# A hybrid HGRN2, Conformer and mixture-of-experts layer on one core: router and expert input from x1 without its norm, the shared expert in the stream of pieces

## The chip, the cores and the metric

The kernel runs on one core of one Trainium2 chip. The time is device microseconds of that core, from the median of several runs; a profiled execution has its own time and, inside it, a span from its first to its last instruction.

## What is computed

One layer is applied to 128 context tokens and 128 latent tokens of width 1024 (T = 256 columns in all). A pre-norm with adaLN modulation feeds a bidirectional gated recurrence and a convolution branch; their merged projection `mix` is added to x. Then follows the part that the change is about, for each of the two token sets with its own modulation:

```python
xf = x + gate1 * mix                                             # x1 in the kernel
h = _rmsnorm(xf, norm2_g) * (1.0 + scale2) + shift2
t = h
scores = sigmoid(t @ w_router)                                   # 64 experts
sel = scores + router_bias                                       # groups: best 4 of 8 groups, then best 8 experts
combine = scores of the chosen / their sum * 2.5
act = silu(t @ Wg_e) * (t @ Wu_e) * combine                      # for each expert e, 256 wide
routed = sum_e act_e @ Wd_e
shared = (silu(t @ Sg) * (t @ Su)) @ Sd
y = _rmsnorm(xf + gate2 * (routed + shared), final_norm_g)
```

The rms factor is a number for each token, the gain `norm2_g * (1 + scale2)` and the shift are numbers for each channel. So h = rms * (gain * x1) + shift, and the router's logits are rms * ((gain * x1) @ w_router) + shift @ w_router.

## The kernel before

**Layout.** Activations are kept with channels on the partitions: `x_t` (later x1) and `h_t` are [128, 8, 256], block k holding channels 128k to 128k + 127 of all 256 tokens. Every engine has its own program in order, and semaphores order the engines against each other. SP issues nearly all transfers, in the order of its program.

**First part.** The weights of the projections come as 2 MB blocks through a ring of four places. At its end TensorE runs `ph0`, `ph1` (projections of the recurrence branch), waits until VectorE has merged the branches (`merged`), and runs `wo0` and `wo1`, each in two quarters; behind each quarter VectorE adds into x_t (L1153) and ScalarE squares it (L849), and TensorE sums the squares (L1669).

**Front of the experts (L1156 to L1316).** x1 is transposed to tokens and stored to DRAM for the end (L854, L544). GpSimd takes the inverse root (L615), TensorE spreads it over the partitions (L1688), VectorE and GpSimd multiply x1 by it (L1164, L662), VectorE applies gain and shift (L1173, 16 instructions) into h_t. The router product is 16 matmuls (L1696). Four banks `hr` take h_t to tokens by transposes (L1676), from which ScalarE copies `h_hi` (rounded) and `h_full`, and GpSimd makes `h_lo`, their difference (L670): the gathers use both. VectorE picks the experts (L1219 to L1241 make `mask`), TensorE counts with a triangular matrix (L1747 to L1753), VectorE makes the positions and the one-hot matrices `sel_p` (L1179), the order of the experts (`e_row`, L1275) and tables for overflow. The shared expert's gate and up products (L1706, weights `w_sg`, a 2 MB transfer of its own) lie on TensorE between these.

**The stream.** There are 26 steps. A step works on one, two, three or four experts (STEPS; widths of tokens 128, 64 or 32 side by side, four experts at a time in steps 3, 7, 10, 14, 18, 21 and 25). Each expert has three pieces of 1 MB: gate_up half 0, gate_up half 1, down. The pieces are numbered in order of use (`CHUNK_NO`) and go around 18 places (`PLACES`, KB offsets in SBUF). Piece n may be loaded only when piece n - 18 was used (`freed`, L549). The first 18 pieces are of six fixed experts and are loaded while the first part ends; places are shared with its buffers. All later ones need `e_row`. On TensorE a step is gate_up (L1821), the last step's results scattered to tokens (`last_results`, L1741), transposes of the activation (L1859), in every second step the gathers for two more steps (L1718), and down (L1868). `shared_down` (L1799, 8 matmuls) is in step 6.

**The end.** SP waits for the last use of places 15, 16 and 17, then reloads gate2 as rows (L585), x1 (L587) and the final gain (L588) into them. VectorE multiplies and adds (L1372, L1377), a norm follows, and the result is stored.

## Time and profile before

| | us |
|---|---|
| Median of 3 runs | 917.65 |
| Lowest and highest | 916.11, 921.73 |
| Profiled execution | 918.28 |
| its span | 916.5 |
| its mean granted TensorE clock | 0.963 |
| TensorE matmul busy in the span | 836.9 (91%) |
| VectorE, ScalarE, GpSimd busy | 362.3, 196.9, 100.2 |
| Moved by DMA | 283.61 MB, mean 309 GB/s |

The engines are PE (TensorE matmul), PEld (its weight loads), DVE (VectorE), ACT (ScalarE), POOL (GpSimd) and SP; SPq is SP's queue of transfers. A matmul in f32 is recorded as two records. L12 is line 12 of the kernel. An idle time in brackets is that of the engine just before the instruction, with what ended it. An engine's high share says little by itself; what counts is which wait ends last in a stretch.

### The profile page before, as it was taken

What the parts mean: (1) busy time and instruction counts of PE and PEld (TensorE: products, weight loads), DVE (VectorE), ACT (ScalarE), POOL (GpSimd) and SP (SyncE); (2) the same over time, 40 slices, a digit from 0 to 9 for tenths busy, and PEclk for the clock granted to TensorE, in tenths of its full rate; (3) what the DMA queues carried; (4) which work ended last, traced back from release to release, by engine and by line L of the source; (5) the groups of instructions that cost most, each with busy time, mean ns of one, the idle gap of its engine ahead of it and who ended that gap; (6) DMA issues with size and microseconds to landing.
All of it is one profiled execution on the core that took longest, in us unless ns stands there. A gap on an engine that the chain in (4) does not pass through costs nothing.

```text
span 916.5 us, 12390 instructions
## 1 busy us (share of the span) xinstructions
PE 836.9 (91%) x5069; PEld 559.6 (61%) x5069; DVE 362.3 (40%) x719; ACT 196.9 (21%) x311; POOL 100.2 (11%) x69
## 2 busy tenths in 40 slices
PE   4699999999899999979999999978999989799983
PEld 2488989669899988868555455434455534245321
DVE  1226899379799541145312212111222122112114
ACT  3124433033354130014111111111112111011001
POOL 1000626105234210012000000000000000000000
PEclk9799999999899999998999999988999999999997
DMA  8978878133225469850799999999999999999994
GB/s 315 387 253 324 318 277 316 34 107 139 92 93 184 138 213 377 317 211 1 276 373 420 414 419 413 419 414 417 419 414 418 420 415 415 419 415 419 417 396 148
DMA packets 79075, 283.61 MB, mean 309 GB/s; under 512 B 5161, under 2 KB 9641, under 8 KB 62633
## 3 DMA queue, kind: packets, MB, share of 16 engines
q1 hardware_dynamic: 78664, 282.05, 79.0%
q8 instruction: 42, 0.69, 0.3%
q10 hardware_dynamic: 352, 0.74, 0.3%
q14 instruction: 17, 0.13, 0.0%
HBM read 279.62 MB, written 3.15 MB: 309 GB/s over the span
## 4 chain that ended last, share of the span: by engine, by line
PE 62%; SPq 19%; DMA 10%; DVE 5%; issue 2%; ACT 0%; POOL 0%; DVEq 0%; POOLq 0%
SPq L566 17%; PE bank L1821 10%; PE bank L1473 9%; PE bank L1868 6%; DMA chunk<-in_w_expert_down 5%; PE bank L1485 5%; PE bank L1493 5%; PE bank L1487 5%; PE bank L1508 3%; PE bank L1718 3%; PE bank L1741 3%; PE bank L1528 3%; DMA ring<-in_w_ada 2%; DMA chunk<-in_w_expert_gate_up 2%; PE bank L1441 2%
## 5 line engine op out<-in xcount | busy, mean ns | idle before, releaser
L1821 PE MATMUL bank<-chunk,xg 128*64 128x512 f32 (+2 forms) x1024 | 201.6, 622 | 21.4 <-DMA chunk<-in_w_expert_gate_up 21.0
L1821 PEld LDWEIGHTS bank<-chunk,xg 128*64 128x64 f32 (+2 forms) x1024 | 63.6, 130 | 154.7 <-issue 138.5
L1868 PE MATMUL bank<-chunk,act_t 128*64 128x512 f32 (+2 forms) x512 | 105.2, 647 | 9.2 <-DMA chunk<-in_w_expert_down 9.1
L1323 DVE SCALAR_TENSOR_TENSOR act_r<-bank,w_slot,sil 128x256 f32<-128x256 f32 x26 | 12.6, 483 | 192.4 <-ACT sil L883 192.4
L615 POOL TENSOR_TENSOR small<-small 128x4 f32<-128x4 f32 (+2 forms) x9 | 10.3, 1139 | 589.1 <-DVE small L1381 484.2
L1335 DVE TENSOR_TENSOR y_lo<-bank,y_hi 128x512 fp32r<-128x512 f32 x52 | 35.9, 691 | 83.4 <-ACT y_hi L896 83.4
L1868 PEld LDWEIGHTS bank<-chunk,act_t 128*64 128x64 f32 (+2 forms) x512 | 31.5, 134 | 61.1 <-issue 60.3
L896 ACT ACTIVATE y_hi<-bank 128x512 fp32r<-128x512 f32 x52 | 31.1, 597 | 112.2 <-PE bank L1868 112.2
L883 ACT ACTIVATE sil<-bank 128x256 f32<-128x256 f32 x26 | 10.0, 385 | 207.9 <-PE bank L1821 207.9
L1718 PE MATMUL bank<-sel_p,h_hi 128*128 128x256 f32 x208 | 52.8, 294 | 0.9 <-DVE act_s L1279 0.9
L1007 DVE SCALAR_TENSOR_TENSOR conv<-upad,dw,conv 128x256 f32<-128x256 f32 x120 | 52.6, 510 | 0.0
L1718 PE MATMUL bank<-sel_p,h_lo 128*128 128x256 f32 x208 | 50.7, 282 | 0.0
L1741 PE MATMUL bank<-y_hi,sel_t 128*128 128x512 f32 x104 | 44.8, 431 | 2.1 <-DVE small L1363 2.1
L979 DVE TENSOR_TENSOR w_lo<-ring,w_hi 128x1024 fp32r<-128x1024 f32 x28 | 33.8, 1248 | 29.8 <-ACT w_hi L723 29.8
L1741 PE MATMUL bank<-y_lo,sel_t 128*128 128x512 f32 x104 | 40.9, 393 | 0.0
L1293 DVE COPY xg<-bank 128x512 f32<-128x512 f32 x26 | 18.0, 692 | 57.7 <-PE bank L1718 57.7
L1718 PEld LDWEIGHTS bank<-sel_p,h_hi 128*128 128x128 f32 x208 | 39.4, 189 | 1.6 <-DVE act_s L1279 1.1
L1718 PEld LDWEIGHTS bank<-sel_p,h_lo 128*128 128x128 f32 x208 | 39.5, 190 | 0.0
L1528 PE MATMUL bank<-qk,k_mix 128*128 128x128 f32 x224 | 31.4, 297 | 5.2 <-issue 4.7
L1741 PEld LDWEIGHTS bank<-y_hi,sel_t 128*128 128x128 f32 x104 | 19.5, 187 | 24.7 <-issue 18.2
L1528 PEld LDWEIGHTS bank<-qk,k_mix 128*128 128x128 f32 x224 | 29.7, 202 | 6.8 <-issue 6.0
L1485 PE MATMUL bank<-h_hi,w_hi 128*128 128x256 f32 x224 | 32.1, 286 | 1.1 <-DVE w_lo L979 1.1
(269 smaller groups left out, 1290.7 us busy)
## 6 DMA issues: line engine op xcount, KB each, us to landing
chunk<-in_w_expert_gate_up SPq DMA_DIRECT2D x128, 1024.0 KB, 21.4
chunk<-in_w_expert_down SPq DMA_DIRECT2D x64, 1024.0 KB, 23.0
ring<-in_w_in SPq DMA_DIRECT2D x16, 2048.0 KB, 10.6
ring<-in_w_ada SPq DMA_DIRECT2D x12, 2048.0 KB, 14.1
ring<-in_w_proj_hgrn SPq DMA_DIRECT2D x2, 2048.0 KB, 7.9
ring<-in_w_out SPq DMA_DIRECT2D x2, 2048.0 KB, 13.6
ring<-in_w_proj_conv SPq DMA_DIRECT2D x1, 2048.0 KB, 7.9
w_sg<-in_w_shared_gate_up SPq DMA_DIRECT2D x1, 2048.0 KB, 10.0
```

What stands on the lines that cost most here:

```text
L566: sp.dma_start(dst, src).then_inc(s_chunk[place], 16)
L1007: ins = V.scalar_tensor_tensor(dst, src, tap, dst, ALU.mult, ALU.add)
L1335: V.tensor_tensor(y_lo[h][:, :], bank[(3 - b, 2 + b)[h]][:, :], y_hi[h][:, :].bitcast(F32), ALU.subtract).then_inc(y_ready, 1)
L1473: ins = mm(b[:, c * T:(c + 1) * T], w[:, k, col:col + P], rhs[:, k, :], start=(k == 0), stop=(k == kk - 1))
L1485: mm(out, part_hi(n, q)[:, k, :], h1_hi[:, k, :], start=(k == 0), stop=False)
L1487: mm(out, part_lo(n, q)[:, k, :], h1_hi[:, k, :], start=False, stop=False)
L1493: ins = mm(out, part_hi(n, q)[:, k, :], (h1_lo if n < apart else h1_rest)[:, k, :], start=False, stop=(k == KD - 1))
L1528: ins = mm(out, k_mix[:, at_ * P:(at_ + 1) * P], query_mix(level, at_), start=True, stop=True)
L1718: ins = mm(bank[part % 2][:, c * 2 * P:(c + 1) * 2 * P], src[:, s, k, :], sel_p[:, s, :], start=(n == 0), stop=(n == 3))
L1741: ins = mm(y_acc[s][h][:, :], sel_t[b][:, s * P:(s + 1) * P], part[h][:, :], start=(first and part is y_hi), stop=(last and part is y_lo))
L1821: ins = mm(bank[2 + b][row:row + width, :], xg[:, k, c:c + width], w[:, k % 4, :], start=(k == 0), stop=(k == KD - 1))
L1868: ins = mm(out[row:row + width, :], act_t[:, c, row:row + width], w[:, c, h * 512:(h + 1) * 512], start=(c == 0), stop=(c == 1))
```

## The change

h_t now first holds gain * x1, without rms and shift. VectorE writes it behind each quarter of wo. The router product (`router`, by blocks k, into two banks) is made from it, partly ahead of the last sum of squares; VectorE makes the logits from it with rms as a scalar and the row `b_row` = shift @ w_router (two new small product groups ahead of wo0). The four `hr` banks become products: a diagonal of 1/rms times the row of shifts (`shift_row`, loaded back from the stored `mod_rows`, which now hold shift2 and gate2), plus gain * x1 by the identity. ScalarE writes h_hi with rms as its scale, and VectorE writes h_lo (`h_rest`) in the same way; h_full and GpSimd's part are gone. x1's transposes are split around this, and its store to DRAM is ahead of piece 17. In the routing VectorE treats both token sets in one instruction where it had two.

The shared expert moves into the stream: its gate and up weights are pieces 60 and 61 in front of step 8, its down weights a piece in front of step 11, 195 pieces in all. The gate product runs in step 8, the up product in step 10, both from h_t, which VectorE completes in steps 2 to 5 (`shared_input`), and shared_down in step 11. The order of the places changes, and at the end SP waits for the last use of places 13 to 17.

The diff's core:

```diff
-SHARED_STEP = 6
+SHARED_GATE, SHARED_UP, SHARED_DOWN = 8, 10, 11
 CHUNK_NO = {}
 for n_step, n_items in enumerate(ITEMS_OF):
-    if n_step == SHARED_STEP:
-        CHUNK_NO["shared"] = len(CHUNK_NO)
+    if n_step == SHARED_GATE:
+        CHUNK_NO["shared gate and up", 0] = len(CHUNK_NO)
+        CHUNK_NO["shared gate and up", 1] = len(CHUNK_NO)
+    if n_step == SHARED_DOWN:
+        CHUNK_NO["shared down"] = len(CHUNK_NO)
     for n_part in range(3):
         for n_item in range(n_items):
             CHUNK_NO[n_step, n_part, n_item] = len(CHUNK_NO)
...
-PLACES = [152, 112, 120, 80, 88, 0, 8, 144, 16, 24, 72, 32, 40, 48, 56, 160, 168, 64]
-AFTER_SHARED = (15, 16)
+PLACES = [152, 160, 168, 112, 120, 80, 88, 0, 8, 144, 16, 24, 72, 32, 40, 48, 56, 64]
 EXTRA_PLACES = 12
+FINAL_PLACES = (13, 14, 15, 16, 17)
...
             sp.wait_ge(g2_evac, 1)
-            sp.dma_start(A["gate2"], g2_cols[:, :]).then_inc(s_g2_kept, 16)
-            sp.dma_start(w_sg[:, :, :], cols(A["w_shared_gate_up"][0], 0)).then_inc(s_sg, 16)
+            sp.dma_start(A["mod_rows"], mod_cols[:, :]).then_inc(s_g2_kept, 16)
...
+            def mod_row(m, s):
+                return A["mod_rows"].rearrange("(k s) (m c) -> s m k c", s=NS, m=2)[s:s + 1, m].broadcast_to([P, KD, P])
...
+                if number == 3:
                     sp.wait_ge(o_ready, 4)
-                if number == 4:
+                    sp.wait_ge(s_g2_kept, 16)
+                    for s in range(NS):
+                        sp.dma_start(shift_row[:, s, :].rearrange("p (k c) -> p k c", k=KD), mod_row(0, s)).then_inc(s_shift, 16)
+                if number == 6:
...
+                if number == 17:
+                    sp.wait_ge(t1_evac, 4)
+                    sp.dma_start(A["x1"].rearrange("s p d -> p s d"), x1_out[:, :, :]).then_inc(s_x1_kept, 16)
+                    sp.wait_ge(s_x1_kept, 16)
                 load_fixed(number)
-            evacuated(sp, "t1", 3)
-            sp.dma_start(A["x1"].rearrange("s p d -> p s d"), x1_out[:, :, :]).then_inc(s_x1_kept, 16)
-            filled(sp, "su")
-            for number in AFTER_SHARED:
-                load_fixed(number)
             def freed(number):
-                if CHUNK_AT[number] == "shared":
+                if CHUNK_AT[number][0] == "shared gate and up":
+                    sp.wait_ge(su_ready, 1)
+                    return
+                if CHUNK_AT[number] == "shared down":
...
+                if step == SHARED_GATE:
+                    for half in range(2):
+                        number = CHUNK_NO["shared gate and up", half]
+                        freed(number - NCHUNK)
+                        sp.dma_start(gu_tile(place_of(number)), cols(A["w_shared_gate_up"][0], 0)[:, 4 * half:4 * half + 4, :]).then_inc(s_chunk[place_of(number)], 16)
...
-            for number in (max(n for n in CHUNK_AT if place_of(n) == at_) for at_ in (15, 16, 17)):
+            for number in (max(n for n in CHUNK_AT if place_of(n) == at_) for at_ in FINAL_PLACES):
                 freed(number)
             sp.wait_ge(s_g2_kept, 16)
             for s in range(NS):
-                sp.dma_start(g2row[:, s, :].rearrange("p (k c) -> p k c", k=KD), A["gate2"].rearrange("(k s) c -> s k c", s=NS)[s:s + 1].broadcast_to([P, KD, P])).then_inc(s_g2_back, 16)
+                sp.dma_start(g2row[:, s, :].rearrange("p (k c) -> p k c", k=KD), mod_row(1, s)).then_inc(s_g2_back, 16)
...
-            pool.wait_ge(inv2_done, 1)
-            for j in (2, 3):
-                nc.gpsimd.tensor_tensor(h_t[:, 2 * j:2 * j + 2, :], x_t[:, 2 * j:2 * j + 2, :], inv2[:, :].unsqueeze(1).broadcast_to([P, 2, T]), ALU.mult).then_inc(x1n_done, 1)
-            for j in range(4):
-                evacuated(pool, "hr", j)
-                if j == 0:
-                    pool.wait_ge(s_x1_kept, 16)
-                s, hf = j // 2, j % 2
-                ps = slice(64 * hf, 64 * hf + 64)
-                nc.gpsimd.tensor_tensor(h_lo[:, s, :, ps], h_full[:, s, :, ps], h_hi[:, s, :, ps].bitcast(F32), ALU.subtract).then_inc(hr_lo, 1)
...
+            act.wait_ge(lg_done, 1)
+            nc.scalar.activation(score.rearrange("p s e -> p (s e)"), logits, ACT.Sigmoid).then_inc(lg_sig, 1)
...
-                nc.scalar.activation(h_hi[:, s, :, ps].rearrange("t k p -> t p k"), src, ACT.Copy)
-                nc.scalar.activation(h_full[:, s, :, ps].rearrange("t k p -> t p k"), src, ACT.Copy).then_inc(act_evac, 1)
-            filled(act, "sg", 0)
-            nc.scalar.activation(sil_s[:, :, :].rearrange("p c t -> p (c t)"), fill_bank("sg")[:, :], ACT.Silu).then_inc(act_evac, 1)
+                nc.scalar.activation(h_hi[:, s, :, ps].rearrange("t k p -> t p k"), src, ACT.Copy, scale=rms2[:, s:s + 1]).then_inc(h_hi_done, 1)
+            x1_by_token(2)
+            x1_by_token(3)
...
+                if n == SHARED_GATE:
+                    act.wait_ge(sg_ready, 1)
+                    nc.scalar.activation(sil_s[:, :, :].rearrange("p c t -> p (c t)"), bank[1][:, :], ACT.Silu).then_inc(sg_done, 1)
...
+                evacuated(dve, *key)
+                for kk in range(2):
+                    for s in range(NS):
+                        k = 2 * j + kk
+                        ins = V.tensor_scalar(h_t[:, k, s * P:(s + 1) * P], x_t[:, k, s * P:(s + 1) * P], gain2[:, 2 * k + s:2 * k + s + 1], None, ALU.mult)
+                ins.then_inc(g_done, 1)
...
+            dve.wait_ge(lg_ready, 1)
+            dve.wait_ge(brow_done, 1)
...
+                ins = V.scalar_tensor_tensor(logits[:, s * NE:(s + 1) * NE], bank[6 + s][:, 0:NE], rms2[:, s:s + 1], b_row[:, s * NE:(s + 1) * NE], ALU.mult, ALU.add)
+            ins.then_inc(lg_done, 1)
...
+            own.step(V.tensor_tensor(inv_rms2, ms2, rms2, ALU.mult))
+            for s in range(NS):
+                V.tensor_scalar(diag_inv[:, s * P:(s + 1) * P], ident, inv_rms2[:, s:s + 1], None, ALU.mult).then_inc(diag_inv_done, 1)
...
+            def h_rest(j):
+                dve.wait_ge(h_hi_done, j + 1)
+                s, hf = j // 2, j % 2
+                src = fill_bank("hr", j)[:, :].rearrange("t (p k) -> t p k", k=KD)
+                ps = slice(64 * hf, 64 * hf + 64)
+                V.scalar_tensor_tensor(h_lo[:, s, :, ps].rearrange("t k p -> t p k"), src, rms2[:, s:s + 1], h_hi[:, s, :, ps].rearrange("t k p -> t p k").bitcast(F32), ALU.mult, ALU.subtract).then_inc(dve_evac, 1)
...
+            own.step(V.copy_predicated(selm.rearrange("p s (g j) -> p (s g) j", g=8), gmask.rearrange("p s g -> p (s g)").unsqueeze(2).broadcast_to([P, 16, 8]).bitcast(U32),
+                                       sel.rearrange("p s (g j) -> p (s g) j", g=8)))
...
+            filled(dve, "hr", 3)
+            h_rest(0)
+            h_rest(1)
             dve.wait_ge(lg_mask, 1)
+            dve.wait_ge(cnt_ready, 1)
+            own.step(V.scalar_tensor_tensor(posm, bank[5][:, 0:NS * NE].rearrange("p (s e) -> p s e", s=NS), 1.0, mask, ALU.add, ALU.mult))
+            own.step(V.tensor_scalar(pos_f[:, :, :], posm[:, :, FIRST_FIXED:NE], 1.0, None, ALU.subtract))
+            dve.wait_ge(s_cstx, 16)
+            one_hots(0)
+            h_rest(2)
+            h_rest(3)
             own.step(V.tensor_tensor(comb, score, mask, ALU.mult))
...
+            def shared_input(j):
+                if j == 0:
+                    dve.wait_ge(inv2_done, 1)
+                pair = h_t[:, 2 * j:2 * j + 2, :]
+                own.step(V.tensor_tensor(pair, pair, inv2[:, :].unsqueeze(1).broadcast_to([P, 2, T]), ALU.mult))
+                for kk in range(2):
+                    for s in range(NS):
+                        k = 2 * j + kk
+                        hh = h_t[:, k, s * P:(s + 1) * P]
+                        ins = V.tensor_scalar(hh, hh, mod_v[:, M_SH2 + k, s:s + 1], None, ALU.add)
+                ins.then_inc(h2_done, 1)
...
+            pe.wait_ge(s_wr, 16)
+            for k in range(KD):
+                ins = mm(bank[6][0:NE, 0:NS], w_r[:, k, :], mod_v[:, M_SH2 + k, :], start=(k == 0), stop=(k == KD - 1))
+            ins.then_inc(bcol_ready, 1)
             project("ph1", o_t)
...
+            pe.wait_ge(bcol_done, 1)
+            for s in range(NS):
+                ins = mm(bank[6][:, s * NE:(s + 1) * NE], b_col[:, s:s + 1].broadcast_to([NE, P]), consts[0:NE, C_ID:C_ID + NE], start=True, stop=True)
+            ins.then_inc(brow_ready, 1)
...
+            def router(k):
+                if k % 2 == 0:
+                    pe.wait_ge(g_done, k // 2 + 1)
+                for s in range(NS):
+                    ins = mm(bank[6 + s][:, 0:NE], h_t[:, k, s * P:(s + 1) * P], w_r[:, k, :], start=(k == 0), stop=(k == KD - 1))
+                return ins
...
+            def gained_to_tokens(j):
                 s, hf = j // 2, j % 2
-                b = open_fill(name, j)
+                b = open_fill("hr", j)
+                pe.wait_ge(diag_inv_done, s + 1)
+                mm(b[:, :], diag_inv[:, s * P:(s + 1) * P], shift_row[:, s, hf * 512:(hf + 1) * 512], start=True, stop=False)
                 for i in range(4):
-                    ins = nc.tensor.transpose(b[:, i * P:(i + 1) * P], src[:, 4 * hf + i, s * P:(s + 1) * P], ident)
+                    ins = mm(b[:, i * P:(i + 1) * P], h_t[:, 4 * hf + i, s * P:(s + 1) * P], ident, start=False, stop=(i == 3))
...
+            pe.wait_ge(brow_done, 1)
+            for k in range(6):
+                router(k)
             sum_squares(3)
-            for j in range(1, 4):
-                to_tokens("t1", x_t, j)
-            pe.wait_ge(diag2_done, 2)
-            mm(bank[5][:, 0:T], ones[:, :], diag2[:, :], start=True, stop=True).then_inc(spread2, 1)
-            pe.wait_ge(s_wr, 16)
-            pe.wait_ge(ms2_done, 2)
-            for s in range(NS):
...
+            def shared_up(name, n):
+                pe.wait_ge(h2_done, 4)
+                pe.wait_ge(gbk_evac, n)
+                for half in range(2):
+                    number = CHUNK_NO["shared gate and up", half]
+                    pe.wait_ge(s_chunk[place_of(number)], 16 * (number // NCHUNK) + 16)
+                for c in range(2):
+                    col = (0 if name == "gate" else FF) + c * P
+                    for k in range(KD):
+                        w = gu_tile(place_of(CHUNK_NO["shared gate and up", k // 4]))
+                        ins = mm(bank[1][:, c * T:(c + 1) * T], w[:, k % 4, col:col + P], h_t[:, k, :], start=(k == 0), stop=(k == KD - 1))
+                ins.then_inc(sg_ready if name == "gate" else su_ready, 1)
...
-            shared_up("su", 0)
-            shared_up("su", 1)
             pe.wait_ge(built, 1)
-            pe.wait_ge(hr_lo, 4)
-            evacuated(pe, "sg")
+            evacuated(pe, "hr", 3)
             gather(0)
+            gather(1)
             pe.wait_ge(hot_done, 1)
             mm(bank[4][0:1, 256:256 + RANKED], consts[0:NE, C_ECOL:C_ECOL + 1], hot[0:NE, 0:RANKED], start=True, stop=True).then_inc(order_ready, 1)
-            evacuated(pe, "su")
-            gather(1)
             pe.wait_ge(ga_evac, 1)
             gather(2)
             pe.wait_ge(nx_done, 1)
...
             turn(0, weights_of(0))
+            pe.wait_ge(diag2_done, 2)
+            mm(bank[7][:, 0:T], ones[:, :], diag2[:, :], start=True, stop=True).then_inc(spread2, 1)
...
+                if n == SHARED_GATE:
+                    shared_up("gate", n)
+                if n == SHARED_UP:
+                    shared_up("up", n)
                 gate_up(n)
                 if n == 1:
                     pe.wait_ge(items_done, 2)
-                if n == SHARED_STEP:
+                    pe.wait_ge(inv2_done, 1)
+                if n == SHARED_DOWN:
                     shared_down()
                 if n:
```

## Rows read from the trace of the kernel before

**Rows 1.** The page: GB/s moved in 40 equal slices of the span

```profile
GB/s 315 387 253 324 318 277 316 34 107 139 92 93 184 138 213 377 317 211 1 276 373 420 414 419 413 419 414 417 419 414 418 420 415 415 419 415 419 417 396 148
```

**Rows 2.** By stretches: window, PE, PEld, DVE, ACT, POOL busy, PEclk, DMA share, GB/s

```profile
700.00:800.00 100.00, 90.78 (x515) 45.38 (x513) 21.62 (x55) 14.98 (x29) 0.00 (x0) 0.97 1.02 417
```

**Rows 3.** The chain of waits in time, 535 us to the end: start, us, what

```profile
542.02 7.07 PE bank L1799 x16
...
572.69 3.61 PE bank L1821 x16
...
601.22 22.43 DMA chunk<-in_w_expert_down
...
870.98 24.98 DMA chunk<-in_w_expert_down
...
896.21 5.29 PE bank L1868 x32
```

**Rows 4.** TensorE in order of time, 380 to 460: start, us, line, tiles, [idle]

```profile
398.80 1.84 PE L1669 MATMUL bank<-ones,tmp 128*128 128x1 f32 x16
...
401.79 1.51 PE L1676 MATMUL bank<-consts,x_t 128*128 128x128 f32 x12
...
409.17 7.52 PE L1696 MATMUL bank<-w_r,h_t 128*128 128x64 f32 x32 [4.93 <-DVE h_t L1173]
...
419.67 7.14 PE L1706 MATMUL bank<-h_t,w_sg 128*128 128x256 f32 x32 [0.42 <-ACT h_full L868]
...
441.99 3.65 PE L1821 MATMUL bank<-chunk,xg 128*64 128x512 f32 x16 [0.38 <-issue]
```

**Rows 5.** Busy time by stretches, the router product; PEclk is the third last column

```profile
408.00:412.00 4.00, 2.83 (x12) 2.73 (x12) 4.00 (x16) 0.00 (x0) 0.17 (x1) 0.50 0.94 352
```

**Rows 6.** VectorE in order of time, 400 to 442: norm, routing, copies

```profile
407.08 5.02 DVE L1173 TENSOR_SCALAR h_t<-h_t,small,mod 128x128 f32<-128x128 f32 x16
...
417.03 0.36 DVE L1219 TENSOR_TENSOR rt<-rt,b_router 128x64 f32<-128x64 f32 x2 [4.45 <-ACT rt L860]
...
425.18 1.23 DVE L1241 TENSOR_TENSOR rt<-rt 128x128 f32<-128x128 f32 x1
426.44 0.29 DVE L1243 TENSOR_TENSOR rt<-rt 128x128 f32<-128x128 f32 x1
...
441.09 0.69 DVE L1293 COPY xg<-bank 128x512 f32<-128x512 f32 x1 [1.98 <-PE bank L1718]
```

**Rows 7.** GpSimd in order of time: the last of four subtractions in L670

```profile
424.99 1.26 POOL L670 TENSOR_TENSOR h_lo<-h_full,h_hi 128x512 fp32r<-128x512 f32 x1 [0.52 <-ACT h_full L868]
```

**Rows 8.** VectorE in order of time: 512 elements, a stride of eight

```profile
251.45 1.20 DVE L1080 TENSOR_TENSOR fg<-fg 128x512 f32<-128x512 f32 x1
```

**Rows 9.** TensorE in order of time: waits for pieces in steps 10 and 18

```profile
603.61 3.64 PE L1821 MATMUL bank<-chunk,xg 128*32 128x512 f32 x32 [0.21 <-DMA chunk<-in_w_expert_gate_up]
...
623.89 1.94 PE L1868 MATMUL bank<-chunk,act_t 128*32 128x512 f32 x8 [2.59 <-DMA chunk<-in_w_expert_down]
...
753.33 3.29 PE L1868 MATMUL bank<-chunk,act_t 128*32 128x512 f32 x16 [3.80 <-DMA chunk<-in_w_expert_down]
```

**Rows 10.** DMA issues: tiles, count, KB each, us to landing

```profile
chunk<-in_w_expert_gate_up SPq DMA_DIRECT2D x128, 1024.0 KB, 21.4
...
chunk<-in_w_expert_gate_up SPq DMA_DIRECT2D x1, 1024.0 KB, 5.4
...
ring<-in_w_proj_hgrn SPq DMA_DIRECT2D x1, 2048.0 KB, 7.8
...
s<-in_state_hgrn SPq DMA_DIRECT2D x1, 0.5 KB, 10.8
```

**Rows 11.** VectorE in order of time: the residual at the end

```profile
906.23 1.23 DVE L1377 TENSOR_TENSOR fin<-fin,x 128x1024 f32<-128x1024 f32 x1
```

**Rows 12.** The page, costliest groups: busy us, mean ns, idle before, releaser

```profile
L1821 PE MATMUL bank<-chunk,xg 128*64 128x512 f32 (+2 forms) x1024 | 201.6, 622 | 21.4 <-DMA chunk<-in_w_expert_gate_up 21.0
...
L1868 PE MATMUL bank<-chunk,act_t 128*64 128x512 f32 (+2 forms) x512 | 105.2, 647 | 9.2 <-DMA chunk<-in_w_expert_down 9.1
```

More of the change, by code:

```diff
@@ L242, in build @@
         rms2 = sm(154, 2)
+        inv_rms2 = sm(164, 2)
+        b_col = small[0:NE, 166:168]
         ssqf = sm(156, 2)
@@ L569, in _ @@
             for step in range(FIXED_STEPS, NSTEPS):
-                if step == SHARED_STEP:
-                    number = CHUNK_NO["shared"]
+                if step == SHARED_GATE:
[3 more added lines that the diff above has]
+                        sp.dma_start(gu_tile(place_of(number)), cols(A["w_shared_gate_up"][0], 0)[:, 4 * half:4 * half + 4, :]).then_inc(s_chunk[place_of(number)], 16)
+                if step == SHARED_DOWN:
+                    number = CHUNK_NO["shared down"]
                     freed(number - NCHUNK)
@@ L1239, in _ @@
[L1239 to L1240 removed]
+                own.mark(V.max(best[:, s, :], selm[:, s, :]))
+            own.wait()
+            for s in range(NS):
+                own.mark(V.match_replace(rep[:, s, :], best[:, s, :], selm[:, s, :], BIG))
+            own.wait()
             V.tensor_tensor(mask, rep, selm, ALU.not_equal).then_inc(lg_mask, 1)
+            filled(dve, "hr", 3)
@@ L1247, in _ @@
                 own.mark(V.tensor_scalar(comb[:, s, :], comb[:, s, :], wrec[:, s:s + 1], ROUTED_SCALE, ALU.mult, ALU.mult))
-            dve.wait_ge(cnt_ready, 1)
-            for s in range(NS):
-                own.mark(V.scalar_tensor_tensor(posm[:, s, :], bank[5][:, s * NE:(s + 1) * NE], 1.0, mask[:, s, :], ALU.add, ALU.mult))
-            own.wait()
-            for s in range(NS):
-                own.mark(V.tensor_scalar(pos_f[:, s, :], posm[:, s, FIRST_FIXED:NE], 1.0, None, ALU.subtract))
-            own.wait()
-            dve.wait_ge(s_cstx, 16)
-            one_hots(0)
             own.mark(V.scalar_tensor_tensor(key_row[0:NE, :], bank[5][0:NE, 192:192 + NE], 64.0, consts[0:NE, C_KEY:C_KEY + NE], ALU.mult, ALU.add))
@@ L1791, in shared_down @@
             def shared_down():
-                number = CHUNK_NO["shared"]
+                number = CHUNK_NO["shared down"]
+                pe.wait_ge(act_s_done, 1)
                 pe.wait_ge(s_chunk[place_of(number)], 16 * (number // NCHUNK) + 16)
```

185 lines of the change are left out of this document (91 added, 94 removed), and 2 rows, old and new, of the table number.

## Prediction

> **What bounds the kernel.** I read the page's forty slices first [rows 1]: from about 480 us to the end the DMA moves some 417 GB/s, and earlier it comes and goes. The table by stretches says the same and puts TensorE beside it [rows 2]: between 700 and 800 us the sixteen DMA engines are busy without a break (share 1.02) while TensorE is busy nine tenths. So the second half is paced by the stream of 1 MB pieces (64 experts x 3, plus shared down). The chain of waits gives two landings in that stretch [rows 3]: the last piece of step 10 (number 84, from 0) lands at 601.22 + 22.43 = 623.65, the last of all (number 192) at 870.98 + 24.98 = 895.96. That is 272.31 / 108 = 2.52 us a piece. What starts this stream is the front: piece 18 goes into a place that is free only when the first gate_up half of step 0 is done, 3.65 us behind 441.99 [rows 4]. The time is therefore the start of gate_up(0), plus the pieces at 2.52, plus holes in the stream, plus the tail behind 895.96.
>
> **The front, gain about 13.4.** Before, from 400.64 (three of the four sums of squares done) TensorE goes through x1 transposes, an idle wait of 4.9 us for the norm, router, hr transposes, shared gate, counts, shared up, gather; after, it has almost no gap. I add up the new order from rows.
> - New small products for the router's shift, 16 records in front of wo0, as the one-column ones of L1669 (0.11 each) [rows 4]: +1.7. The row product and its copy lie in TensorE's wait for `merged`, in which VectorE has two instructions to do. Mod rows: one more transpose, 0.1, left out. Sums 1 and 2 end at 402.3.
> - Router: 7.52 us at a granted clock of 0.50, the lower of the two levels, 1.2 GHz; TensorE had stood idle 4.9 us before it fell [rows 4, 5]. At the upper level, 2.4 GHz, half: 3.76. Six of eight blocks 2.8 (405.1), the late sum 0.9 (406.0), the last two 0.9 (406.9).
> - VectorE has scaled x_t by the gain by then (four of 0.31, as L1173 [rows 6], behind each quarter of wo1: 1.25). Logits 0.4, inverse rms and two diagonals 0.7: 408.1.
> - Routing on VectorE took 417.03 to 426.41, 9.4 us [rows 6]. Four instructions of it, of which one is shown, stand at 0.8 to 1.2 us where their like take 0.2 to 0.3, one being L1241 beside L1243, and they end as the four GpSimd subtractions (L670) end [rows 6, 7]. These go: -3.3. Merging the two token halves drops eleven instructions of 0.2 to 0.3 against 0.07 more for each wider one: about -1.2. Left: 5.0, the mask at 413.1, no longer the last wait.
> - The four hr banks are now products instead of transposes: 512 columns of the diagonal times shift plus four of 128 columns, twice the 0.88 of an L1799 product (16 records, 7.07 us) [rows 3]: 1.77 each, 7.1 from 408.0 to 415.1. x1 transposes 2 and 3, 0.5 each (L1676) [rows 4]: 416.1; counts 1.2: 417.3. ScalarE's copies into h_hi, half as many as before, keep pace.
> - VectorE makes h_lo: nearest is a 512-element instruction with far strides, 1.20 us [rows 8]; the bound below is the 0.7 of a plain 512-element eviction, above it 1.5, a quarter more for the PSUM source. I take 1.2, since the writes step by 512 bytes. Two from 415.1 to 417.5, positions and one-hots 1.5, two more: 421.4. Only then may gather(0) run; it ran at 435.1.
> - Behind that, with the durations that VectorE's instructions have between 426.4 and 441.8 (the first and the last of some thirty in [rows 6]), weights 1.3, order 1.1, overflow 1.35, e_row 0.2, diag2 0.5, xg copy 0.7, gather(3) 1.0, copy 0.7, spread 0.4 are now serial on VectorE and TensorE: gate_up(0) at 428.6 against 441.99. Gain 13.4, bounds 12 and 15.
>
> SP: it now waits for the mod row store behind three pieces already issued, which keep the DMA busy 7.5 us; shift rows cost less transfer than w_sg, which is gone. The x1 store and piece 17 must land before the ranked loads: the store is issued near 418 and has until 432.3, when the first place comes free; two transfers of 6 us fit. VectorE's four shared_input blocks (2.4 us each, L1164 and L1173) lie beside a gate_up of 7 us.
>
> **What it puts into the stream, +5.0.** Shared gate and up are pieces 60 and 61, in place of a transfer that had idle DMA around it. 2 x 2.52 = 5.0 on the bound.
>
> **The hole, +7.9.** Pieces 60 and 61 come for step 8 and are given back only when `su_ready` comes, in step 10; piece 78 needs 60's place and SP issues in order, so nothing passes it. When is su_ready? Step 8 started at 572.69 [rows 3]; take off 13.4 and the 7.07 of shared_down, which moves from step 6 to 11: 552.2. Shared gate 7.14 (L1706, 32 records [rows 4]): 559.4. Steps 8 and 9 took 603.61 - 0.21 - 572.69 = 30.7 [rows 9]: 590.1. Shared up 7.14: 597.2. An undisturbed stream would have landed piece 78 at 623.65 - 6 x 2.52 - 13.4 = 595.1, so the queue is drained. A single piece issued into an idle DMA lands 5.4 to 6.0 us later (5.4 in [rows 10]): 602.9. Hole 7.8 to 8, bounds 5 (TensorE 3 faster) and 11. The stream, being the bound up to 890, doesn't give it back.
> The Trainium skill, "DMA: Bandwidth & Descriptors", in the section on where the fixed cost goes and its formula, has about 2.0 us plus bytes over 436 GB/s for a transfer, 4.4 us for 1 MB; the row says 5.4. By the page the hole would be an estimated 6.9 and the time 1 us less.
>
> After the hole, is TensorE in the way? Step 10 is data-starved (its down waited 2.6 us before [rows 9]), so it follows the stream; shared_down then puts it about 3 us later than before through steps 11 to 17, while the stream is 13.4 - 5.0 - 7.9 = 0.5 earlier. Step 18 waited 3.8 us for data [rows 9], which takes this up. Pieces land 21 us after issue in the median [rows 10], so places come back in time.
>
> **The tail, +4.5.** SP waits for the last use of places 13 to 17 before it reloads gate2, x1 and final gain. Before, those were pieces 177 to 179 (places 15 to 17), and the reloads flowed behind the last pieces. Now there are 195, the last two lie in places 13 and 14, and the wait ends with the last down of all, at 896.21 + 5.29 = 901.5 in old time [rows 3]. Price from there: two g2row transfers, 1 MB in 512-byte runs, then x1, 1 MB. A like transfer (s0, same size and runs) landed 10.8 after issue, and the 2 MB issued 0.6 before it landed at 7.8 [rows 10], so the runs cost 3.6 us where whole rows cost 2.5. First transfer 2.9 (5.4 less 2.5) + 3.6 + 2.5 for x1 = 9.1 with 0.1 for the issue. VectorE needed x1 at 906.23 [rows 11], 4.7 after 901.5. So the tail grows by 4.4, say 4.5; bounds 2 (latency shared) and 8. gate2 (needed at +3.4, there at +6.6) hides under x1; final gain lands before its use.
>
> **Sum.** Profiled execution 918.28 (span 916.5 plus 1.8 around it). 918.28 - 13.4 + 5.0 + 7.9 + 4.5 = 922.3. The median shown is 0.6 below that execution: 921.7.
>
> **Rivals.**
> 1. The places come back in time: no hole, 913.8. For it: the median issue-to-landing of 21.4 us [rows 10] says that much is in flight. Against: SP can't issue past 78, and its drain point is 2 us before su_ready. 12%.
> 2. The reloads cost nothing at the end, if x1 is needed later than I think: 917.2. With 1 as well: 909.3. 8% and 4%.
> 3. Slower by a mechanism of its own: TensorE is granted the low level during the hr products, as in 408 to 412 [rows 5]. Then they last 14.2, all of it ahead of h_lo: +7.1, 928.8. It decides if TensorE stands idle some 4 us before them; I find no gap over 1 us. 8%.
> 4. TensorE becomes a second bound behind step 11, as it waits only 21.4 + 9.2 us for data in all of the stream [rows 12] and gets 14.3 more: places late, a second hole of some 5: 926.7. It decides if step 18 finds its data waiting by more than 4 us. 8%.
> The forecast has 60%, with 917 to 926 of its own.
>
> **How the numbers follow.** About 1%, 9 us, is what a measurement here can tell: faster means under 908.5, slower over 926.8. Faster needs rivals 1 and 2 and a little more: 0.05. Slower: rival 3, half of rival 4, and the upper edge of the forecast where hole and tail are both long: 0.17. Same: 0.78. The range must take in rival 1 and most of 3: 911 to 929.
>
> **What would show it.** gate_up's first row near 428.6, no idle of TensorE between 400 and 420, clock 1.00 there; VectorE's L1241-like row at 0.3; SP waiting for TensorE's shared up near 590 to 597, and a stretch of 7 to 8 us with a DMA share near 0.3; share 1.02 after it; g2row issued behind the last down and VectorE's residual waiting for x1. Wrong would be a stream that never drains there, or a front gain under 10.

## The result, and the profile after

| | before | after |
|---|---|---|
| median (us) | 916.88 of 4 runs (914.49 to 921.73) | 926.50 of 4 runs (924.89 to 928.16) |
| profiled execution / its span | 918.28 / 916.5 | 928.06 / 926.2 |
| mean granted clock of TensorE in it | 0.963 | 0.959 |

The ratio is 1.0098, interval 1.005 to 1.0147: about 1% slower, just under the bound that the prediction set for a difference (926.8). The forecast was 921.7 in 911 to 929; 926.5 lies in that range, but outside the 917 to 926 that the forecast had for its own case. The spans differ by 9.7 us. All four terms of the prediction are there with the sign foretold; three have another size. Front and tail are read in the traces, and the pieces are counted at the stream's pace. The hole's cost is what the last landing leaves over: 895.96 less the front's 11.34 plus 5.04 for the pieces would have been 889.66, and it came at 898.41. So it is arithmetic, and no check, that the four add up to the difference of the spans; that TensorE's wait and not something else makes the 8.75 is shown below and by run 2.

| term | predicted | from the traces |
|---|---|---|
| front: start of gate_up(0) | -13.4 | 441.99 to 430.65: -11.3 |
| two more pieces | +5.0 | +5.0 (2 at the pace of 2.52) |
| hole before piece 78 | +7.9 | +8.75 (what is left over) |
| tail, from the start of the last down | +4.5 | 20.3 to 27.5: +7.2 |
| sum | +4.0 | +9.65 (spans: +9.7) |

**The front.** TensorE after the change, in order of time (start, us, line, tiles, [idle before]):

```profile
400.76 2.92 PE L1732 MATMUL bank<-w_r,h_t 128*128 128x64 f32 x24
403.48 1.81 PE L1724 MATMUL bank<-ones,tmp 128*128 128x1 f32 x8
405.15 1.95 PE L1732 MATMUL bank<-w_r,h_t 128*128 128x64 f32 x8
406.89 1.92 PE L1753 MATMUL bank<-consts,x_t 128*128 128x128 f32 x8
408.60 1.86 PE L1740 MATMUL bank<-shift_row,diag_inv 128*128 128x512 f32 x2
...
416.44 1.04 PE L1753 MATMUL bank<-consts,x_t 128*128 128x128 f32 x8
...
418.28 0.42 PE L1829 MATMUL bank<-rt,ones 128*64 128x64 f32 x4
422.23 0.55 PE L1793 MATMUL bank<-sel_p,h_hi 128*128 128x256 f32 x1 [3.52 <-DVE h_lo L1242]
...
430.65 3.65 PE L1901 MATMUL bank<-chunk,xg 128*64 128x512 f32 x16
```

The router takes 4.9 us in two parts instead of 7.52 [rows 4], and the x1 transposes and the hr products follow it without a gap. The first gather waits for VectorE's h_lo, as foretold. VectorE's routing, first and last row:

```profile
408.17 0.28 DVE L1246 TENSOR_TENSOR rt<-rt,b_router 128x128 f32<-128x128 f32 x1
...
412.88 0.29 DVE L1269 TENSOR_TENSOR rt<-rt 128x128 f32<-128x128 f32 x1
...
416.64 2.13 DVE L1242 SCALAR_TENSOR_TENSOR h_lo<-bank,small,h_hi 128x512 fp32r<-128x512 f32 x2 [3.47 <-PE bank L1742]
```

The mask is done at 413.17, 5.0 us after the routing starts (9.4 in [rows 6]). The row that stood at 1.23 is at 0.29, and h_lo costs 1.07 each. The clock, in stretches of 5 us (window, PE, PEld, DVE, ACT, POOL busy, PEclk, DMA share, GB/s):

```profile
400.00:405.00 5.00, 5.00 (x41) 5.00 (x40) 1.74 (x12) 0.63 (x1) 0.00 (x0) 0.85 0.94 334
405.00:410.00 5.00, 5.00 (x20) 4.27 (x20) 2.89 (x26) 1.48 (x3) 0.70 (x1) 0.50 0.21 85
410.00:415.00 5.00, 5.00 (x30) 3.63 (x29) 2.90 (x14) 2.41 (x3) 0.00 (x0) 0.97 0.01 3
415.00:420.00 5.00, 3.70 (x32) 3.13 (x30) 3.24 (x6) 3.22 (x4) 0.00 (x0) 1.00 0.06 24
420.00:425.00 5.00, 2.77 (x13) 2.81 (x14) 4.67 (x19) 0.60 (x1) 0.00 (x0) 0.55 0.55 193
```

It falls twice. The first time it is down to 0.73 between 403 and 404 and to 0.50 from 404 to 410, and TensorE shows no idle time in the records from 370.4 on. The second time is between 420 and 421, where it had been idle since 418.7. The prediction had 1.00 throughout.

**The stream.** The page's slices (compare [rows 1]):

```profile
GB/s 318 387 275 316 325 279 272 76 105 93 92 147 128 174 232 385 317 91 158 386 397 417 418 409 416 228 417 417 420 414 417 419 414 418 415 418 418 418 290 160
```

In the second half one slice of 23 us stands at 228 among neighbours at 417. In finer stretches of the same kernel:

```profile
588.00:592.00 4.00, 4.00 (x24) 1.66 (x21) 2.23 (x7) 0.60 (x1) 0.00 (x0) 1.00 0.66 272
592.00:596.00 4.00, 4.00 (x20) 3.36 (x19) 0.69 (x1) 0.60 (x1) 0.00 (x0) 1.00 0.00 0
596.00:600.00 4.00, 4.00 (x24) 2.93 (x26) 0.58 (x1) 0.00 (x0) 0.00 (x0) 1.00 0.00 0
600.00:604.00 4.00, 2.95 (x28) 0.65 (x20) 0.10 (x1) 0.00 (x0) 0.00 (x0) 1.00 0.88 291
620.00:700.00 80.00, 77.58 (x391) 40.51 (x390) 17.00 (x43) 11.82 (x23) 0.00 (x0) 1.00 1.02 417
700.00:800.00 100.00, 93.78 (x528) 47.73 (x526) 22.09 (x56) 15.37 (x30) 0.00 (x0) 0.98 1.02 417
```

The idle parts of the first four, 1.36 + 4 + 4 + 0.48, make 9.8 us without a transfer, and the share of 1.02 that follows shows that nothing of it is given back. By the landings, piece 77 came at 592.6 and piece 78 at 604.6, 12.0 apart, where a piece takes 2.5 in the unbroken stream: 9.5 more. What ended it stands in the chain of waits (start, us, what):

```profile
588.69 3.58 PE bank L1948 x16
592.27 7.12 PE bank L1785 x32
599.41 0.04 SPq L585
...
876.03 22.39 DMA chunk<-in_w_expert_down
898.41 0.25 issue
898.66 5.21 PE bank L1948 x32
...
904.97 10.23 DMA x<-x_kept
915.25 0.04 issue
915.29 1.23 DVE fin L1423
```

L1785 is shared up. It ends at 599.39 (foretold 597.2), and only then does SP issue again; it had waited 27.1 us for it. Piece 78 is issued at 599.55. The DMA issues of that stretch (tiles, count, KB, us to landing):

```profile
chunk<-in_w_expert_gate_up SPq DMA_DIRECT2D x1, 1024.0 KB, 5.1
```

The last piece lands at 898.41 instead of 895.96 [rows 3].

**The tail.** The same chain goes over the last down and then over a transfer of 10.23 us, the reload of x1, where before VectorE's residual ran at 906.23 without waiting [rows 11]. SP's issues and VectorE's waits:

```profile
903.92 1.00 SPq L609 DMA_DIRECT2D g2row<-mod_rows_kept  x2
904.97 1.84 SPq L611 DMA_DIRECT2D x<-x_kept  x1
...
912.73 1.28 DVE L1418 TENSOR_TENSOR fin<-g2row,bank 128x512 f32<-128x512 f32 x2 [6.98 <-DMA g2row<-mod_rows_kept]
915.29 1.23 DVE L1423 TENSOR_TENSOR fin<-fin,x 128x1024 f32<-128x1024 f32 x1 [1.28 <-DMA x<-x_kept]
```

The reloads are issued 0.05 us behind the last down. x1 lands at 915.2, 11.3 us after that down, where 9.1 was forecast.

### The profile page after: what moved, and what is told of

It reads as the page before. It is cut to its first block, busy times and chain, and to the rows that moved or that the text cites. A ratio compares the mean times of both kernels' runs of the same rounds, so it can differ in the third digit from the quotient of the medians.

```text
span 926.2 us, 12507 instructions
## 1 busy us (share of the span) xinstructions
PE 841.5 (91%) x5114; PEld 563.8 (61%) x5114; DVE 364.9 (39%) x738; ACT 194.7 (21%) x309; POOL 91.6 (10%) x63
## 4 chain that ended last, share of the span: by engine, by line
PE 66%; SPq 18%; DMA 8%; DVE 5%; issue 2%; POOL 0%; ACT 0%; DVEq 0%; POOLq 0%
SPq L585 15%; PE bank L1901 12%; PE bank L1519 9%; PE bank L1948 6%; PE bank L1531 5%; PE bank L1539 5%; PE bank L1533 5%; PE bank L1793 4%; PE bank L1816 3%; PE bank L1554 3%; PE bank L1574 2%; DMA chunk<-in_w_expert_down 2%; DMA ring<-in_w_ada 2%; DMA chunk<-in_w_expert_gate_up 2%; PE bank L1487 2%
## 5 line engine op out<-in xcount | busy, mean ns | idle before, releaser
L1901 PE MATMUL bank<-chunk,xg 128*64 128x512 f32 (+2 forms) x1024 | 203.6, 631 | 27.5 <-DMA chunk<-in_w_expert_gate_up 27.5
L1948 PE MATMUL bank<-chunk,act_t 128*64 128x512 f32 (+2 forms) x512 | 100.8, 610 | 4.5 <-DMA chunk<-in_w_expert_down 4.4
L639 POOL TENSOR_TENSOR small<-small 128x4 f32<-128x4 f32 (+2 forms) x9 | 10.2, 1138 | 622.5 <-DVE small L1427 513.2
## 6 DMA issues: line engine op xcount, KB each, us to landing
chunk<-in_w_expert_gate_up SPq DMA_DIRECT2D x128, 1024.0 KB, 20.7
```

Of the source, the lines that this page charges most:

```text
L1901: ins = mm(bank[2 + b][row:row + width, :], xg[:, k, c:c + width], w[:, k % 4, :], start=(k == 0), stop=(k == KD - 1))
L1948: ins = mm(out[row:row + width, :], act_t[:, c, row:row + width], w[:, c, h * 512:(h + 1) * 512], start=(c == 0), stop=(c == 1))
```

## The experiments

Two theories stood against each other. The first is the prediction's: hole and tail are two waits of SP on places that are given back late, each removable without touching the bytes. The second: the change fails because TensorE, with 14.3 us more work in the stream, has become a second bound, so that holes filled in one place come up in another. Runs 8, 9 and 10 below ask about the front. The median of the kernel before, run on the same chip beside them, is given with each.

**1. The tail alone.** Final tiles moved off places 13 and 14:

```diff
-FINAL_PLACES = (13, 14, 15, 16, 17)
+FINAL_PLACES = (15, 16, 17)
...
-        fin = at("fin", 48, [P, NS, D])
+        fin = at("fin", 32, [P, NS, D])
...
-        x1 = at("x1", 32, [P, NS, D])
+        x1 = at("x1", 48, [P, NS, D])
```

(`fin_sq` goes to 40 and `fin_g` to 56.)

> The changed kernel with its last reloads put into places whose last piece is used early: x1 at 48 and the final gain at 56 (places 15 and 16), fin and its squares at 32 and 40 (places 13 and 14), so that the wait at the end is for places 15 to 17 again. Theory (the tail was lengthened by the wait for the last down): the 7.2 us by which its tail is longer than before (27.5 against 20.3 behind the start of the last down) go, 926.5 to 919.3. Rival (x1 and gate2 are not what the end waits for, the cost lies in the stream): under 1 us.

Measured: 922.22 (before 917.62), ratio 1.0045, interval 1.003 to 1.0061. SP in order of time:

```profile
868.55 12.89 SPq L585 DMA_DIRECT2D chunk<-in_w_expert_down  x3
881.64 14.29 SPq L609 DMA_DIRECT2D g2row<-mod_rows_kept  x2
895.97 3.66 SPq L611 DMA_DIRECT2D x<-x_kept  x1
```

The reloads now flow behind the last pieces. From the start of the last down to the end of the span it is 900.11 to 920.8, 20.7 us, as before the change (20.3), and 6.8 less than in the changed kernel. The spans differ by only 5.4, as in this execution the last piece landed 1.5 us later (899.86), 1.1 of which is there at gate_up(0) already. The median fell by 4.3 against the changed kernel's 926.50 (4.9 against run 5), where 7.2 was expected. By the ratios to the kernel before, it is 4.9 against the first runs of the changed kernel and 5.6 against run 5, with intervals of 3 to 5 us. So the trace shows the wait gone and gives its price as 6.8; the time confirms the gain but not its full size, and where the rest went isn't shown.

**2. The hole alone.** Shared up one step earlier:

```diff
-SHARED_GATE, SHARED_UP, SHARED_DOWN = 8, 10, 11
+SHARED_GATE, SHARED_UP, SHARED_DOWN = 8, 9, 11
...
                 pe.wait_ge(gbk_evac, n)
+                if name == "up":
+                    pe.wait_ge(sg_done, 1)
```

> The changed kernel with the shared up product one step earlier, in step 9 instead of 10; TensorE does the same work. Theory (the DMA ran dry for 9.8 us because pieces 60 and 61 hold their places until step 10): su_ready comes about 17 us earlier, the queue never drains there, 926.5 to 916.7. Rival (the 14.3 us of shared products on TensorE are what delays the stream, wherever they lie): the time stays within 1 us of 926.5.

Measured: 916.47 (before 917.62), ratio 1.0, interval 0.9978 to 1.0021. That is 10.0 us under the changed kernel. Stretches where the hole was:

```profile
588.00:592.00 4.00, 4.00 (x20) 2.25 (x17) 0.48 (x1) 0.38 (x1) 0.00 (x0) 1.00 1.02 422
592.00:596.00 4.00, 4.00 (x36) 3.96 (x35) 0.77 (x2) 1.58 (x3) 0.00 (x0) 1.00 1.02 418
596.00:600.00 4.00, 4.00 (x25) 1.46 (x26) 2.16 (x7) 0.60 (x1) 0.00 (x0) 1.00 1.02 426
```

TensorE does the same work, the stream never stops, and the last piece lands at 889.05 instead of 898.41, though gate_up(0) started 0.5 later here. The hole comes back whole, as expected (916.7), and nothing took its place.

**3. Both.**

> Both edits together, tail places and up product in step 9. Theory: the two terms add, 926.5 - 7.2 - 9.8 = 909.5, faster than the kernel before by 7. Rival: with the hole gone TensorE, with 14.3 us more to do, becomes the bound behind step 10, and 4 to 8 of the 9.8 come back as other holes: 914 to 918.

Measured: 911.04 (before 917.62), ratio 0.993, interval 0.9916 to 0.9943. This is faster than before: the front's gain remains and pays for the two pieces. The two repairs about add up: 4.3 and 10.0 alone, 15.5 together, where 17.0 was expected. The profiled execution is the fastest of the five (909.27), with a front in which the clock stayed at 1.00 until 420 (below), so its rows are kinder than the median.

**4. A quarter of the bytes of the two shared pieces, in the kernel of 3.** The kernel loads one row block of four of each, so its shared expert is computed from incomplete weights.

```diff
-                        sp.dma_start(gu_tile(place_of(number)), cols(A["w_shared_gate_up"][0], 0)[:, 4 * half:4 * half + 4, :])
+                        sp.dma_start(gu_tile(place_of(number))[:, 0:1, :], cols(A["w_shared_gate_up"][0], 0)[:, 4 * half:4 * half + 1, :])
```

> As the run with both edits, but of the two shared gate and up pieces only a quarter of the bytes is loaded (the shared expert's result is then wrong, all else is computed). Theory (the stream is the bound, so two pieces cost 5.0 us wherever they lie in it): 1.5 pieces less is 3.8 us less than the run with both edits. Rival (TensorE paces this stretch, bytes are free there): no difference, under 1 us.

Measured: 906.99 (before 917.62), ratio 0.9872, interval 0.9853 to 0.9891. 1.5 MB less gives 4.05 us against 2 x 0.75 x 2.52 = 3.8.

**5. The changed kernel once more,** as the reference of the later runs: 927.10 (before 916.78), ratio 1.0106, interval 1.0079 to 1.0133. gate_up(0) at 430.69, shared up at 592.32, the reload of x1 10.89 us.

> The changed kernel once more, unaltered, as the reference for the next runs of this call. Every theory: 924 to 928.

**6. The edit of 4 in the changed kernel,** shared expert again from incomplete weights. Are pieces and hole two independent terms, as the sum had them?

> The changed kernel with only a quarter of the bytes of pieces 60 and 61 (the shared expert's result is then wrong, all else is computed). Theory: once the stream runs dry in front of piece 78, its restart is set by su_ready, which is TensorE's, so all bytes ahead of it are free; the hole grows by what the bytes give back, the time stays within 1 us of the changed kernel. Rival (the terms of the prediction's sum add up each by itself): 1.5 pieces less, -3.8.

Measured: 927.80 (922.64 to 931.83), ratio 1.0113, with 927.10 for the unaltered one beside it. The 3.8 us are worth nothing here; the times spread too much to say it alone, but the trace shows why. Its stretches:

```profile
584.00:588.00 4.00, 4.00 (x36) 3.95 (x36) 1.29 (x2) 1.20 (x2) 0.00 (x0) 1.00 0.45 186
588.00:592.00 4.00, 4.00 (x19) 1.43 (x18) 1.64 (x7) 1.04 (x2) 0.00 (x0) 1.00 0.02 4
592.00:596.00 4.00, 4.00 (x20) 3.54 (x19) 0.69 (x1) 0.15 (x1) 0.00 (x0) 1.00 0.00 0
596.00:600.00 4.00, 4.00 (x29) 2.50 (x31) 0.69 (x1) 0.00 (x0) 0.00 (x0) 1.00 0.16 25
```

The pieces ahead of number 78 are through sooner (piece 77 at 587.3, in run 5 at 592.3), piece 78 lands at 603.8 (604.5), and the hole is about 14 us instead of 9.8. It ends when shared up ends (591.44 + 7.17), and that is set by TensorE.

**7. Less TensorE work, in the kernel of 3.** Shared gate and up over two of eight blocks of the contraction, some 10.7 us of TensorE less; the shared expert's result is incomplete.

```diff
-                    for k in range(KD):
+                    for k in (0, KD - 1):
```

> The run with both edits, but the shared gate and up products use two of their eight blocks of channels, 10.7 us less on TensorE (the shared expert's result is then wrong, all else is computed). Theory (the stream is the bound of that kernel): within 1 us of 911.0. Rival (TensorE, with 14.3 us more to do, has become a second bound, which is why both edits gave 15.5 and not 17): 1.5 to 4 us less.

Measured: 912.34 (905.94 to 917.65; before 916.78), ratio 0.9939, interval 0.9914 to 0.9964, with 911.04 for the kernel of 3. There is no gain in the median, though the times spread more than the others, and in the profiled execution the front was slow (gate_up(0) at 432.77, against 427.95 in the kernel of 3). From there to the end of the span it took 479.0 us, against 479.5. By the two intervals a gain of over 2 us is unlikely. A second bound would have returned several of the 10.7; together with run 2 that theory is out, save for a remainder of 1 or 2 us. TensorE's slack did shrink, though: the down of step 18, which waited 3.80 us for its piece before the change [rows 9], waited 0.51 in the changed kernel.

**8. The cause of the 9.4 us of routing.** In the kernel before, GpSimd's four subtractions are held until the mask is done:

```diff
                 evacuated(pool, "hr", j)
                 if j == 0:
+                    pool.wait_ge(lg_mask, 1)
                     pool.wait_ge(s_x1_kept, 16)
```

> The kernel before, with GpSimd's four subtractions (h_lo) held back until the mask is made; every instruction stays. Theory (they held up four of VectorE's routing instructions, 3.3 us of 9.4): the stretch from the first add of the routing to the end of the mask falls to 6.1 us, and the time stays, as TensorE's counts wait for the shared gate product. Rival (these instructions are slow by their own form, as a short operand broadcast): the stretch stays at 9.4.

Measured: 916.13 (before 917.48), ratio 0.9986; VectorE in order of time:

```profile
415.48 0.36 DVE L1220 TENSOR_TENSOR rt<-rt,b_router 128x64 f32<-128x64 f32 x2 [4.45 <-ACT rt L861]
...
421.38 0.29 DVE L1242 TENSOR_TENSOR rt<-rt 128x128 f32<-128x128 f32 x1
...
422.56 1.85 DVE L1248 TENSOR_SCALAR rt<-rt 128x64 f32<-128x64 f32 x2
```

The routing takes 6.2 us instead of 9.4: the 3.3 us that the prediction laid to GpSimd's L670 [rows 6, 7] are its doing, within 0.1. Held back, they fall on other rows (L1248, two in 1.85), and the time stays. The Trainium skill, "SBUF — State Buffer", in the section on who interferes with whom, says that a VectorE instruction with two SBUF inputs contends with a GpSimd instruction that reads SBUF. The row at 0.29 instead of 1.23, which has two, agrees; L1248 has only one and was slowed too, so that sentence doesn't cover all of it.

**9. The wait ahead of the gather, in the kernel of 3.** `shift_row` gets a place of its own and piece 16 is loaded behind the hr products, so that VectorE can make h_lo(0) to (2) before the counts:

```diff
-PLACES = [152, 160, 168, 112, 120, 80, 88, 0, 8, 144, 16, 24, 72, 32, 40, 48, 56, 64]
+PLACES = [152, 160, 168, 120, 80, 88, 0, 8, 144, 16, 24, 72, 32, 40, 48, 56, 112, 64]
...
-        shift_row = at("shift_row", 128, [P, NS, D])
+        shift_row = at("shift_row", 112, [P, NS, D])
...
+                if number == 16:
+                    filled(sp, "hr", 3)
...
-            filled(dve, "hr", 3)
             h_rest(0)
             h_rest(1)
+            h_rest(2)
...
             one_hots(0)
-            h_rest(2)
             h_rest(3)
```

(The waits for places move with their numbers, and the final tiles that lay there move too.)

> The run with both edits, and the shift rows in a place of their own (KB 112, whose piece, now number 16, is loaded behind the hr products), so that VectorE makes the first three parts of h_lo while TensorE still works on hr; only the last is left behind the counts. Theory (the front's end is VectorE's h_lo, two parts of 1.1 us behind the counts, and TensorE's idle time of 3.5 us there): gather(0) 1.5 to 2.2 us earlier, TensorE's clock perhaps kept, time 911.0 - 2 = 909. Rival (the front's end is not felt, as the stream's first steps are paced elsewhere): no difference.

Measured: 909.26 (before 916.78), ratio 0.9911, interval 0.9882 to 0.9939. The idle time before the gather fell from 3.52 to 2.54:

```profile
419.54 0.55 PE L1796 MATMUL bank<-sel_p,h_hi 128*128 128x256 f32 x1 [2.54 <-DVE h_lo L1244]
```

From the last sums of squares to the gather it is 19.4 us instead of 20.35 in the kernel of 3, both with the clock at 1.00 until 418. But the clock fell all the same, to 0.67 between 418 and 420 and to 0.50 between 420 and 424, gate_up(0) came at 428.32 (427.95 in the kernel of 3), and the intervals of the two ratios overlap. Whether it gains is open.

**10. The same with TensorE kept busy.** Twelve products of the identity, which nobody reads, between the counts and gather(0):

```diff
+            for _ in range(12):
+                mm(bank[4][:, 0:P], ident, ident, start=True, stop=True)
             pe.wait_ge(built, 1)
```

> The run with the shift rows in their own place, plus twelve 128x128 products of the identity between the counts and gather(0), where TensorE stood idle for 2.5 us (they change nothing of the result; 2.6 us at the upper level). Theory (the idle time let the granted clock fall to 0.50, at which the first three gathers then ran, 3.5 us for two instead of 1.9): clock stays at 1.00 from 416 to 430, gate_up(0) 1.5 to 2 us earlier, time 909.3 - 1.7 = 907.6. Rival (the clock is lost for another reason, or the later front is VectorE's chain anyway): gate_up(0) moves by under 0.5.

Measured: 907.62 (904.87 to 914.94; before 917.48), ratio 0.9896, interval 0.9856 to 0.9937, the lowest median of all whole kernels. TensorE and its clock:

```profile
418.23 2.94 PE L1835 MATMUL bank<-consts 128*128 128x128 f32 x24
420.93 0.36 PE L1796 MATMUL bank<-sel_p,h_hi 128*128 128x256 f32 x1
...
420.00:422.00 2.00, 2.00 (x20) 2.00 (x19) 1.90 (x8) 0.00 (x0) 0.00 (x0) 1.00 1.02 414
422.00:424.00 2.00, 2.00 (x18) 1.76 (x17) 1.75 (x15) 0.60 (x1) 0.00 (x0) 1.00 0.55 225
```

The clock stays at 1.00; the sixteen products of the first two gathers take 2.15 us instead of the 3.75 of run 9, and from gather(0) to gate_up(0) it is 6.7 us (420.93 to 427.59) instead of 8.8. That is a mechanism shown. gate_up(0) itself came only 0.7 earlier than in run 9, where 1.5 to 2 was expected, as in this execution the router part ran at the low level again. The effect on the time, 1.6 us against run 9, is inside the intervals.

## Why the prediction came out as it did

**What bounds the kernel: right.** A stream at 2.52 us a piece, started by gate_up(0), with holes and a tail. Once the stream has run dry, its end follows from shared up alone: it ends at 599.4, the next landing is 5.2 later, 116 more pieces at 2.52 make 896.9; read, 898.41. Of the 1.5 between them 0.6 is one step, piece 79, which landed 3.2 behind piece 78.

**The front, 13.4: direction and parts right, 2.1 too much.** The 11.3 lie outside the recorded bounds of 12 and 15. Routing took the 5.0 forecast. The h_lo copies (1.07 for 1.2) were cheaper. What failed is "clock 1.00 there". The low level up to 410 stretched the second router part to 1.95, the x1 transposes to 1.92 and the first hr products to 1.86; these took 1.08, 1.04 and 1.10 in the kernel of 3 at clock 1.00. That is 2.5 us; as other rows came out 1.7 cheaper, gather(0) was late by 0.8 only (422.23 for 421.4). From there to gate_up(0) it took 8.4 us, not 7.2: the first two gathers at the low level cost 1.6 more (run 10). The prediction's own sum has the gather wait from 417.3 to 421.4, but it didn't see that the wait itself costs clock, and among its signs it named no idle time of TensorE up to 420, which doesn't fit that sum. Rival 3 had this mechanism, tied to an idle stretch in front and to all the hr products; it came for one bank of four, and without an idle stretch.

**The hole, 7.9: right in place and cause, 0.85 too little.** su_ready came at 599.4 for 597.2, which is the 2.1 that the front was late. The landing took 5.2 from there, a little less than the 5.4 to 6.0 forecast, and the DMA share in the hole was 0.00, not near 0.3 as the sign had it. An undisturbed piece 78 would have landed at 592.6 + 2.5 = 595.1, just as forecast, but by luck: the front was 2.1 late, and the stream made up 2.0 of it ahead of the hole (piece 77 landed 13.3 earlier than in the kernel before, gate_up(0) ran 11.3 earlier). Half of that is piece 18, which landed 5.1 after its issue instead of 6.0; the other half came with the first pieces after it. The gap of 9.5, less the 2.0 ahead of it, plus 1.3 by which the 116 pieces behind it took longer than as many before the change, make the 8.8. Of the 1.3 the step to piece 79 is 0.6; other single steps of 3 us and more instead of 2.5 stand in all the traces, at different pieces, and their cause isn't shown. By the Trainium skill, "DMA: Bandwidth & Descriptors", in its fixed-cost formula, which is fitted to transfers issued by GpSimd, 1 MB alone takes 4.4; the two lone pieces of this trace, issued by SP, took 5.1 each, so the row (5.4) was the better guide.

**Two terms that aren't independent: not seen.** The sum added 5.0 for the pieces and 7.9 for the hole. But bytes ahead of a hole that TensorE ends are free: without them the hole is longer (run 6: 14 us, time unchanged), and only without the hole do they cost their 4 us (run 4). The 5.0 belongs to the place where the stream would have been, so their sum was still right. It matters for repairs: removing bytes helped nothing until the hole was gone.

**The tail, 4.5: right in cause, 2.7 too little.** The mis-sized term is the g2row pair: 3.6 us for its 1 MB, worked out from a load that flowed behind 2 MB of another [rows 10]. In the trace the two land 5.7 and 8.4 us after issue and x1 10.2 us after its own, 2.5 behind the second of the pair. From the first issue to the second landing it is 8.8, and with the prediction's 2.9 for the latency the pair takes an estimated 5.9. The same stretch took 9.5 in run 5, 8.5 in run 6 and 8.7 in run 2. The row that the 3.6 came from lists s0 with 0.5 KB; its 1 MB follows from its shape in the kernel. The recorded bound of 8 held the term.

**The rivals.** Rival 1 (places in time) fell: SP did stand 27.1 us. Rival 2 (reloads free) fell: VectorE waited for both. Rival 4 (TensorE second bound) fell: runs 2 and 7, and by its own sign step 18 still waited for data. The likeliest time missed by 4.8 because three shortfalls (2.1, 0.85, 2.7) had one sign. Together they make 5.65, and 922.3 + 5.65 = 927.95 stands against the profiled execution's 928.06, which lies 1.6 above the median. The range held because the bounds of hole and tail did, and because its upper end had been set for rival 3, which didn't come in that form. That 926.5 stayed 0.3 under the bound for "slower" is luck and not a success of the sum.

The mean shares show none of this. What the change got wrong is which place each piece holds and for how long; two constants, four addresses and one wait turned 1.0% slower into 0.7% faster. With runs 9 and 10 it is about 0.9 and 1.0%, but their intervals overlap with that of run 3.

## What to carry to other kernels

In a ring of places fed by one in-order queue, a piece kept across steps stops the whole stream when the queue comes round to its place. Add up when its last reader ends and compare with when the queue drains; here reading it one step earlier was worth 10 us. What is reloaded at the end should lie in places whose last piece isn't the last of all. And a piece of work moved into a saturated stream costs its bytes (4.05 us for 1.5 MB in run 4), unless a hole behind it swallows them (run 6).

## What the hardware showed that was not expected

- **The clock fell while TensorE was busy.** Between 403 and 404 it left 1.00, and from 404 to 410 it was 0.50, with TensorE busy without a gap in the records since 370.4. What ran was products of 64 columns and of one column. In run 3 the same instructions had 1.00 (router parts 2.87 and 1.08, hr products 1.10). Of ten profiled executions with the new front two, runs 3 and 9, kept it there. What decides was not found.
- **It fell to 0.50 within an idle wait of 2.54 us** (run 9), and stayed at 1.00 with twelve unread products in its place (run 10). The Trainium skill, "TensorE: Matmul & The Clock Gate", in the section on loop structure, says that a long wait between products makes the next ones run cold and that dense work keeps them warm. The gathers agree; the router's fall, with no wait ahead of it, is not covered by it.
- **The time of a run tends to go with its mean granted clock.** In run 10: 904.87 at 0.977, 908.17 at 0.971, 914.94 at 0.956. The kernel before beside it: 913.21 at 0.970, 917.48 at 0.964, 921.78 at 0.951. It isn't strict: in run 2 a time of 914.76 has 0.962 and one of 918.81 has 0.968. That spread is as large as most effects here, and is why a repair of 1 or 2 us in the front couldn't be told from none by the time, only by the rows.
- **Loads that spread one row over 128 partitions in 512-byte runs are slow:** an estimated 5.9 us for the 1 MB of the g2row pair (8.8 to its landing, less 2.9), where whole rows take 2.5.
